# A macaron decoder step on one core: the first norm's two first tiles multiply unnormalised rows, and every weight chunk's high part is multiplied before its low part

## What was changed

The first norm takes the form of the other two. The first two tiles multiply x * gain * (1 + scale) with no root, pair by pair, in halves of 266 columns; PE's list has the products of pair g directly behind the turning back of group g. ACT copies both results to z_up, POOL scales them, and silu and product of this pair are done behind the loop's first tile (position 4 of the first turn). Normalised rows are made behind the raw ones as PE frees each row block, and chunk 3 is split among them. The first modulation group comes ahead of the sums of squares on PE. On SP the up-projection chunks 0 and 1 go ahead of modulation chunk 5 instead of 8. Everywhere else, `product` and `modulation` wait for the high part alone, run all products with it, then wait for the low part and run those with it; only a tile whose rows are still being made keeps the old order. New semaphores (fz_*) and shifted counts go with it. The diff, cut; of ACT's and DVE's new functions and ACT's list the new lines alone stand:

```diff
-                elif c == 8:
+                elif c == 5:
...
+            for n in range(PRE):
+                scaled(1 + n, 0, n, T_FFI1, 0, z_up, S_XN1)
...
-                pe.wait_ge(w_lo_ready, c_expr + 1)
+                pe.wait_ge(w_lo_ready if ready is not None else w_hi_ready, c_expr + 1)
                 if first and not (isinstance(t_half, int) and t_half == 0):
                     pe.wait_ge(evac[t % 2], t_half)
                 out = big[t % 2]
                 wh, wl = w_h[c % RING], w_l[c % RING]
+                if ready is None:
+                    for i in range(n):
+                        w = slice(i * P, (i + 1) * P)
+                        for b in (xh, xl):
+                            for hf in range(2):
+                                nc.tensor.matmul(out[:, hf, 0:HALF], wh[:, w],
+                                                 b[:, k0 + i, hf * HALF:(hf + 1) * HALF],
+                                                 start=first and i == 0 and b is xh, stop=False)
+                    pe.wait_ge(w_lo_ready, c_expr + 1)
+                    for i in range(n):
+                        w = slice(i * P, (i + 1) * P)
+                        for hf in range(2):
+                            ins = nc.tensor.matmul(out[:, hf, 0:HALF], wl[:, w],
+                                                   xh[:, k0 + i, hf * HALF:(hf + 1) * HALF],
+                                                   start=False, stop=last and i == n - 1)
+                    ins.then_inc(chunk_done, 1)
+                    return
...
-                pe.wait_ge(w_lo_ready, c_expr + 1)
-                for kt in range(KT):
-                    for s, w in enumerate((w_h[c % RING], w_l[c % RING])):
+                for s, (ready, w) in enumerate(((w_hi_ready, w_h[c % RING]), (w_lo_ready, w_l[c % RING]))):
+                    pe.wait_ge(ready, c_expr + 1)
+                    for kt in range(KT):
...
-                        pe.wait_ge(lo_ready, S_XN1 + 3 * g + 2 + kt % 2)
+                        pe.wait_ge(fz_lo, kt + 1)
                         w = slice(kt * P, (kt + 1) * P)
                         for s, (a, b) in enumerate(((wh, xn_h), (wh, xn_l), (wl, xn_h))):
                             for hf in range(2):
-                                ins = nc.tensor.matmul(big[t][:, hf, 0:HALF], a[:, w],
-                                                       b[:, kt, hf * HALF:(hf + 1) * HALF],
+                                ins = nc.tensor.matmul(big[t][:, hf, 0:ZH], a[:, w],
+                                                       b[:, kt, hf * ZH:(hf + 1) * ZH],
                                                        start=kt == 0 and s == 0, stop=kt == KT - 1 and s == 2)
-                    if g == KT // 2 - 1:
-                        ins.then_inc(chunk_done, 1)
+                        if kt == KT - 1:
+                            ins.then_inc(chunk_done, 1)
+                        elif t == 1:
+                            ins.then_inc(fz_free, 1)
...
-                                    ready=xn_split if k == 0 and not first else None)
+                                    ready=xn_split if k == (FIRST_PAIR_AT if k0 else -1 if first else 0) else None)
...
+            first_back(0)
+            first_rows(4)
             first_sums()
-            for c in range(4, 6):
-                first_rows(c)
-            first_back(0)
+            first_rows(5)
+            first_products(0)
+            first_rows(6)
+            first_rows(7)
+            first_back(1)
+            first_rows(8)
             first_spread()
-            for c in range(6, 10):
-                first_rows(c)
-            first_back(1)
-            for c in range(10, 12):
-                first_rows(c)
-            first_products(0)
+            first_rows(9)
+            first_products(1)
+            first_rows(10)
+            first_rows(11)
             first_back(2)
-            for c in range(12, 14):
-                first_rows(c)
-            first_products(1)
-            for c in range(14, 16):
-                first_rows(c)
+            first_rows(12)
+            first_rows(13)
+            first_products(2)
+            first_rows(14)
+            first_rows(15)
             first_back(3)
             first_rows(16)
-            first_products(2)
+            first_products(3)
             first_back(4)
-            first_products(3)
...
+            def first_raw(g):
                 pair = slice(2 * g, 2 * g + 2)
+                shifts = mod[:, 4 * g:4 * g + 4, :].rearrange("p (k a) n -> p k a n", a=2)[:, :, 1, :]
+                act.wait_ge(fz_gain, g + 1)
+                A(xn_h[:, pair, T:T + NB + 1], shifts, ACT.Copy).then_inc(fz_shift, 1)
+                act.wait_ge(fz_rows, g + 1)
+                A(xn_h[:, pair, NP_:T], ys[:, pair, :], ACT.Copy)
                 for kt in (2 * g, 2 * g + 1):
+                    A(xn_h[:, kt, 0:NP_], x[:, kt, 0:NP_], ACT.Identity, scale=gain[:, kt, 0:1]).then_inc(fz_hi, 1)
+
+            def first_prompt(kt):
+                act.wait_ge(nrm_ready, kt + 1)
+                if kt < KT - 1:
+                    act.wait_ge(fz_free, kt + 1)
+                else:
+                    act.wait_ge(chunk_done, C_FFI1 + PRE)
+                A(xn_h[:, kt, 0:NP_], tb[kt % 4][:, 0:NP_], ACT.Identity, bias=mod[:, 2 * kt + 1, 0:1]).then_inc(hi_ready, 1)
+
+            def first_samples(n):
+                kts = slice(n * KT // 2, (n + 1) * KT // 2)
+                act.wait_ge(src_ready, 1)
+                if n == 0:
+                    act.wait_ge(fz_free, KT // 2)
+                else:
+                    act.wait_ge(chunk_done, C_FFI1 + PRE)
+                A(xn_h[:, kts, NP_:T], ys[:, kts, :], ACT.Copy).then_inc(hi_ready, 1)
+
+            def first_copy(n):
+                act.wait_ge(chunk_done, C_FFI1 + n + 1)
+                A(two(z_tile(z_up, n)), big[n][:, :, 0:ZH], ACT.Copy).then_inc(evac[n], 1)
+
+            act.wait_ge(pad_zero, 2)
             first_take(0)
+            split(C_FFI1, C_FFI1, arrivals(C_FFI1))
+            first_raw(0)
+            split(C_FFI1 + 1, C_FFI1 + 1, arrivals(C_FFI1 + 1))
             act.wait_ge(job_done, 1)
             A(rroot[:, 0:CH + 1], bank[B_SUMS][:, 0:CH + 1], ACT.Sqrt, bias=eps_t[:, :], scale=1.0 / D
               ).then_inc(root_taken, 1)
             first_take(1)
+            first_raw(1)
+            act.wait_ge(job_done, 2)
+            A(z_root(z_up), bank[B_RSTD][:, 0:NP_], ACT.Copy).then_inc(taken[B_RSTD], 1)
             first_take(2)
+            first_raw(2)
+            first_prompt(0)
+            first_prompt(1)
             first_take(3)
             split(C_FFI1 + 2, C_FFI1 + 2, arrivals(C_FFI1 + 2))
+            first_raw(3)
+            first_prompt(2)
             first_take(4)
+            first_samples(0)
+            first_copy(0)
+            split(C_FFI1 + 3, C_FFI1 + 3, arrivals(C_FFI1 + 3))
+            for kt in range(3, 6):
+                first_prompt(kt)
+            first_copy(1)
+            first_samples(1)
+            first_prompt(6)
+            first_prompt(7)
             ffn(C_FFI1, T_FFI1, UP1, UP1_LOOPS, S_HID1, KT, 0)
...
+            def first_gain(g):
                 pair = slice(2 * g, 2 * g + 2)
                 both = mod[:, 4 * g:4 * g + 4, :].rearrange("p (k a) n -> p k a n", a=2)
+                V.scalar_tensor_tensor(gain[:, pair, :], both[:, :, 0, :], 1.0,
+                                       vec[:, V_G1, pair].unsqueeze(2).broadcast_to([P, 2, NB + 1]),
+                                       ALU.add, ALU.mult).then_inc(fz_gain, 1)
+                dve.wait_ge(fz_gain, g + 1)
+                V.tensor_tensor(ys[:, pair, :], x[:, pair, NP_:T], gain[:, pair, 1:], ALU.mult).then_inc(fz_rows, 1)
+
+            def first_raw(g):
+                pair = slice(2 * g, 2 * g + 2)
+                shifts = mod[:, 4 * g:4 * g + 4, :].rearrange("p (k a) n -> p k a n", a=2)[:, :, 1, :]
+                dve.wait_ge(fz_shift, g + 1)
+                V.tensor_tensor(xn_l[:, pair, T:T + NB + 1], shifts, xn_h[:, pair, T:T + NB + 1], ALU.subtract)
                 for kt in (2 * g, 2 * g + 1):
+                    dve.wait_ge(fz_hi, kt + 1)
+                    if kt % 2 == 0:
+                        dve.wait_ge(fz_rows, g + 1)
+                        V.tensor_tensor(xn_l[:, pair, NP_:T], ys[:, pair, :], xn_h[:, pair, NP_:T], ALU.subtract)
+                    V.scalar_tensor_tensor(xn_l[:, kt, 0:NP_], x[:, kt, 0:NP_], gain[:, kt, 0:1], xn_h[:, kt, 0:NP_],
+                                           ALU.mult, ALU.subtract).then_inc(fz_lo, 1)
+
+            def first_prompt(kt):
+                if kt >= 4:
+                    dve.wait_ge(lo_ready, S_XN1 + LOW_AT[kt - 4] + 1)
+                V.scalar_tensor_tensor(tb[kt % 4][:, 0:NP_], x[:, kt, 0:NP_], gain[:, kt, 0:1], z_root(z_up),
+                                       ALU.mult, ALU.mult).then_inc(nrm_ready, 1)
+
+            def first_low(kt):
```

(93 more changed lines are left out.)

109 lines of the change are left out of this document (39 added, 70 removed).

## What the kernel has to compute

```python
def _rms(x, gain):
    return x32 * lax.rsqrt(jnp.mean(x32 * x32, axis=-1, keepdims=True) + EPS) * gain
def _rms_mod(x, gain, shift, scale):
    return _rms(x, gain) * (1.0 + scale) + shift
def _swiglu(x, w_in, w_out):
    g, u = jnp.split(x @ w_in, 2, axis=-1)
    return (silu(g) * u) @ w_out
mod = silu(c) @ w_ada + b_ada        # 9 x 1024 values for each of 9 conditioning rows
x = x + 0.5 * ga1 * _swiglu(_rms_mod(x, g1, sh1, sc1), wf1i, wf1o)
```

## Baseline

| | us |
|---|---|
| median of 3 runs | 1447.16 (1446.06 to 1447.4) |
| profiled execution | 1447.3 |
| its span, first to last instruction | 1445.5 |
| PE busy in the span | 1411.6 |
| DVE busy | 727.6 |
| ACT busy | 560.3 |
| POOL busy | 74.1 |

### Profiler output for the unedited kernel

How to read it: one execution, slowest core, us unless ns; L and a number is a source line. 1 busy time by engine, 2 the same in 40 slices (tenths; PEclk the granted TensorE clock), 3 DMA queues, 4 the chain that set the end, 5 groups by cost and what they waited for, 6 DMA issues and landing times.

```text
span 1445.5 us, 29322 instructions
## 1 busy us (share of the span) xinstructions
PE 1411.6 (98%) x11956; PEld 1378.5 (95%) x11956; DVE 727.6 (50%) x1253; ACT 560.3 (39%) x819; POOL 74.1 (5%) x148
## 2 busy tenths in 40 slices
PE   5999999999999999999999999999999999999997
PEld 4899999999999999999998989999999999999997
DVE  4645454445443676674475666744663333333333
ACT  4534443444232478723444435432452232222221
POOL 1000000000000020000012212200010000000000
PEclk9999999999999999999999999999999999999999
DMA  9455555545323422223253525433222322322331
GB/s 372 129 163 163 155 168 164 161 158 160 110 80 105 139 74 88 74 93 106 78 155 117 173 82 168 151 91 88 88 88 89 98 89 87 95 90 82 94 91 60
DMA packets 50743, 174.04 MB, mean 120 GB/s; under 512 B 6737, under 2 KB 8849, under 8 KB 50289
## 3 DMA queue, kind: packets, MB, share of 16 engines
q1 hardware_dynamic: 44352, 151.68, 33.7%
q0 software_dynamic: 6032, 19.25, 4.1%
q10 hardware_dynamic: 288, 2.13, 0.4%
HBM read 161.28 MB, written 11.75 MB: 120 GB/s over the span
## 4 chain that ended last, share of the span: by engine, by line
PE 88%; DVE 6%; ACT 3%; issue 1%; DMA 1%; POOL 0%; SPq 0%; DVEq 0%; ACTq 0%; POOLq 0%
PE big L629 76%; PE bank L647 2%; DVE w_l L1457 1%; PE bank L958 1%; PE bank L967 1%; PE big L696 1%; PE bank L973 1%; PE big L716 1%; DMA adaw<-w_ada 1%; DVE xn_l L1537 1%; PE bank L991 1%; PE bank L926 1%; PE bank L945 0%; PE bank L762 0%; ACT w_h L1035 0%
## 5 line engine op out<-in xcount | busy, mean ns | idle before, releaser
L1457 DVE TENSOR_TENSOR w_l<-raw,w_h 128x1024 fp32r<-128x1024 f32 (+2 forms) x272 | 321.4, 1186 | 352.2 <-ACT w_h L1036 347.8
L629 PE MATMUL big<-xn_h,w_h 128*128 128x260 f32 x2224 | 452.2, 285 | 5.0 <-DVE w_l L1457 4.4
L629 PE MATMUL big<-xn_l,w_h 128*128 128x260 f32 x2224 | 450.1, 283 | 0.0
L629 PE MATMUL big<-xn_h,w_l 128*128 128x260 f32 x2224 | 447.4, 282 | 0.0
L1036 ACT ACTIVATE w_h<-raw 128x1024 fp32r<-128x1024 f32 (+2 forms) x272 | 276.2, 1020 | 233.8 <-PE big L629 232.4
L629 PEld LDWEIGHTS big<-xn_h,w_h 128*128 128x128 f32 x2224 | 343.0, 188 | 9.5 <-issue 4.5
L629 PEld LDWEIGHTS big<-xn_h,w_l 128*128 128x128 f32 x2224 | 344.7, 189 | 0.0
L629 PEld LDWEIGHTS big<-xn_l,w_h 128*128 128x128 f32 x2224 | 342.6, 188 | 0.0
L629 PE MATMUL big<-hid_h,w_h 128*128 128x260 f32 x660 | 133.3, 283 | 0.0
L629 PE MATMUL big<-hid_h,w_l 128*128 128x260 f32 x660 | 132.7, 282 | 0.0
L629 PE MATMUL big<-hid_l,w_h 128*128 128x260 f32 x660 | 132.7, 282 | 0.0
(11 more groups left out here) (364 smaller groups left out, 1508.6 us busy)
## 6 DMA issues: line engine op xcount, KB each, us to landing
raw<-ff_in SPq DMA_DIRECT2D x88, 512.0 KB, 3.6
raw<-w_mix SPq DMA_DIRECT2D x81, 512.0 KB, 3.7
raw<-w_ada SPq DMA_DIRECT2D x55, 512.0 KB, 3.7
raw<-ff_out SPq DMA_DIRECT2D x32, 512.0 KB, 3.5
adaw<-w_ada SPq DMA_DIRECT2D x17, 512.0 KB, 14.2
cst_c<-st_C POOLq DMA_DIRECT2D x32, 256.0 KB, 4.2
o_Cs<-cst_c POOLq DMA_DIRECT2D x32, 256.0 KB, 3.3
raw<-ff_out SPq DMA_DIRECT2D x16, 384.0 KB, 3.2
```

Of the source, the lines that this page charges most:

```text
L629: ins = nc.tensor.matmul(out[:, hf, 0:HALF], a[:, w], b[:, k0 + i, hf * HALF:(hf + 1) * HALF], start=first and i == 0 and s == 0, stop=las ...
L1457: V.tensor_tensor(w_l[c % RING][:, from_:width], raw[:, c % RING, from_:width], w_h[c % RING][:, from_:width], ALU.subtract).then_inc(w_lo ...
```

## A guess before measuring

PE, busy 98% of the span, bounds the kernel; its start is a relay with DVE and ACT. Start +11.1 (3.3 + 5.8 + 2.0) less 6.4 gives +4.7: 1447.3 + 4.7 = 1452.0 us, range 1446.5 to 1457.

## Measured

Run time stayed within half a per cent, up by 0.22%.

The changed kernel takes 1449.82 us (median; 1448.76 to 1450.62) against 1446.56 for the kernel before on the same chip: a ratio of 1.0022, with a 95% interval of 1.0015 to 1.0030. It is 3.3 us slower; 4.7 us were forecast. The profiled execution of after takes 1449.35 us with a span of 1447.6.

What follows compares the result with a forecast made beforehand.

Steps and rivals of the forecast that it cites:

- First products: Start of the kernel: pair 0 needs no root, so its products start near 22.4 instead of 32.03, 9.6 us earlier.
- The rounds: Pairs of the first norm: transposes directly ahead of their products make a round 8.8 us against 6.0; last pair at 49.4.
- Rival (b): First norm's rounds bound by PE's own work, DVE and ACT needing under 2 us per pair: -8.4, 1439 us; chance 0.11.
- The clock in the first products: First pair: PE idles for chunk 5 just ahead, so one clock fall, 1.7 us; last pair at 51.1, +3.3 us.
- The tail: Last pair's start to first loop tile: DVE's backlog delays chunk 4's low half; 12.1 us, 5.8 more than now.
- The bound by ACT alone: Last pair to first loop tile if DVE had no backlog: ACT's work still makes it 8.9 us, 2.6 more.
- The table load: On ACT before chunk 4's split: 1.28 us; the skill's extra 1.38 us drain, estimated at 0.6 more, left out.
- Later clock falls: PE idling ahead of third pair, fourth pair and first loop tile: 0 to 5.1 us, 2.0 taken, mainly for that tile.
- (a): The clock holds everywhere, so the start costs +7.4: +1.0, 1448.3 us; chance 0.24 together with (d).
- (d): Start as forecast, but DVE's backlog before the first loop tile smaller, +2.6: +1.5, 1449 us; chance 0.24 with (a).
- High parts first: Loops and mixer: PE no longer waits for low halves; 4.3 us in first FFN, two mixer waits, second FFN's 1.2: -6.4.
- Rival (c): Computing with high halves first gains nothing, added waits or order costing what stalls gave: +11.1, 1458 us; chance 0.07.

Runs made afterwards that it cites:

- the relay: Changed kernel with the turning back of group g + 1 ahead of the products of pair g again, ACT's and DVE's work moved to match: 1445.23 us, ratio 0.9995.
- the tail: Changed kernel with chunk 4 split earlier, on ACT before the last normalised rows and table load, on DVE before the last four remainders: 1443.59 us, ratio 0.9985.
- the first norm alone: Changed kernel with the old `product` and `modulation`, so only the new first norm differs from the kernel before: 1459.67 us, ratio 1.0093.
- the experiment that removes them alone: Kernel before, old matmul order, waiting for the high half at the head and the low half at its first use: 1440.77 us, ratio 0.9963.

## Afterwards

### Why the prediction came out

**First products: the number right, one wait wrong.** They come 9.55 us earlier, 9.6 forecast. DVE has the raw remainder ready when PE is through with chunk 5, as was said. But PE did not wait for that chunk: it was issued at 5.98 and took 13.7 us to land, so it was there at 19.7, and PE came to it at 20.33 straight from the sums of squares, without idle. That the number fits so closely is in part luck.

**The rounds: right, and shown.** Rounds of 8.82 and 9.21 us against 8.8 and 9.4, with the three waits for raw remainders that were named (0.85, 2.20 and 3.07). Turning one order back in PE's list gives 6.23 us. Rival (b) falls: its condition, less than 2 us of DVE and ACT work per pair, was not met (3.2, 3.2 and 3.6 us from the end of the turning back to the products of pairs 1, 2 and 3), and even with the relay the new norm is slower than the old one.

**The clock in the first products: the effect right, cause and size wrong.** The step took 1.7 us for a fall behind an idle stretch. There was no idle stretch, and no fall: PE had not yet left the lower level. The row products ahead of the pair take 1.08 us for 16, those at 29.17 take 0.64, and the pair runs at 0.222 us for 266 columns, which is 1.2 GHz, against 0.124 in the second pair. The trace of before had shown this already. The 32 row products at 18.92 took 1.93 us, at a granted clock that reads 1.00 (columns as in the earlier trace rows):

```profile
18.00:20.00 2.00, 2.00 (x27) 1.00 1.03 412
```

The cost is 11.1 - 8.8 = 2.3 us. The rule that the prediction quoted, "TensorE: Matmul & The Clock Gate" of the Trainium skill, What's actually happening, had it right here: the throttled state is where PE starts, and spare work released it.

**The tail: the mechanism right, 1 us short.** The tail is 13.2 us, 12.1 forecast, 6.3 before. Two terms of the list were too small. The first is the wait for ACT's copy of tile 0: with the last pair at the low clock, the products of that tile take 2.80 us (50.48 to 53.28), ACT copies it at 53.52, and DVE waits 1.74 us for the high rows behind the copy where 1.0 was taken. In the kernel with spare matmuls ahead of the first loop tile the clock fell later within the last pair; there tile 0 took 1.86 us, DVE waited 0.90, and the tail is 12.4 us (51.63 to 64.02). The second is the low half of chunk 4 itself, 1.89 us where its two successors take 1.22:

```profile
L1533 DVE TENSOR_TENSOR w_l<-raw,w_h x3: 1216/1217/1892, 61.7 to 64.7; 128x1024 fp32r<-128x1024 f32 x3
```

```profile
61.28 1.26 POOL L525 TENSOR_TENSOR z_up<-z_up 128x512 f32<-128x512 f32 x1 [54.94 <-DVE xn_l L1815]
62.52 1.18 POOL L526 TENSOR_TENSOR z_up<-z_up,rs 128x8 f32<-128x8 f32 x1
```

POOL's scaling, which the prediction put at nothing, began 0.46 us before it, and POOL's own 128x8 operation took 1.18 us there and 0.20 later, at 67.01. In the kernel with chunk 4 split earlier, the low half of chunk 4 stands ahead of POOL's scaling and takes 1.22 us, and the next one, 0.47 us into the scaling, takes 1.90. No run moved the scaling alone, so it is not shown to be the cause.

The bound by ACT alone (8.9) was too low: it left out the high rows 3 to 5, which ACT began at 54.98, as the products ended at 55.01. ACT's list ends only 0.5 us ahead of DVE's, and the kernel that gains 4.7 us at the tile has the split moved on both. By the trace a move on DVE alone would have gained about 0.5 us, an estimate from the 0.5 us between the two lists. The idle in front of the loop tile was forecast at about 4 us and is 4.58.

The table load: ACT's next instruction starts at 60.07, 0.02 us behind it (58.77 + 1.28 = 60.05). The drain of about 1.38 us in the Trainium skill, "ScalarE: Activation LUTs", What ACT_TABLE_LOAD costs, does not show here either. With it the high half would have come near 62.6, behind DVE's 61.74, and the tail would be longer. The 0.6 us that the prediction gave for this does not follow from its own sums, where ACT's 8.9 and 1.38 make 10.3, under DVE's 12.1.

**Later clock falls: right.** 2.0 forecast, mainly for the first loop tile; 1.7 found there. The third pair kept its pace behind 2.20 us of idle (3.12 us from 41.27 to 44.39). Behind the same 2.20 us it ran slow in three other kernels (4.65, 4.63 and 4.60 us: the tail and both kernels with spare matmuls), so the length of the idle time alone does not tell whether the clock falls. The start in all cost 12.4 us in the trace, 13.3 by the medians of the first norm alone, against 11.1: the first pair 0.6 more than its price, the tail 1.1 more. It lies inside the bounds of 7.4 to 14.2. Rivals (a) and (d) fall with it: the clock did not hold, and DVE's backlog was no smaller than counted.

**High parts first: the sign right, the term mis-sized by 3.6 us.** The stalls were 6.4 by forecast and 5.5 by the experiment that removes them alone. The step failed at "the number and size of matmuls stay": from that it did not follow that their pace stays. The new order saves about 0.018 us in each of some 204 tiles' worth of matmuls, 3.7 us by these tiles and 3.8 by the medians. A gain that small per tile has no row of its own; it could have been bounded only by saying that a re-ordering may change the pace of 10,000 matmuls either way. Rival (c), which had it cost something, was the one bound on that side and was given no partner on the other.

**The sum.** +13.3 - 10.0 = +3.3 where +11.1 - 6.4 = +4.7 was forecast. The sign and the time were right partly by luck: two terms that were too small, by 2.2 and by 3.6 us, stood against each other.

### What to carry to other kernels

When a hand-written start works as a relay, ask of every list what the other engines do while this one works. Putting the consumer of a pair directly behind its producer, rather than one pair later, made the first products 4.8 us earlier (11.32 against 16.08 us from PE's first matmul) and the last pair 4.6 us later (40.46 against 35.85). A split operand should be waited for half by half, and its matmuls grouped by half: this part of the change was worth 10 us by itself, and was hidden behind a new first norm that cost 13. Two changes that come together should be timed apart, since their sum looked like a small loss.

### What the runs showed of the hardware

- A run of matmuls of 260 columns goes 0.018 us per 48 faster (5.748 against 5.766 us) when all products with one weight buffer come before all with the other. The pages of before and after both show 11956 weight loads, one for each matmul. The cause is open.
- A wait on a semaphore between the two halves of a tile, long met, costs nothing that shows: 5.748 us a tile with it and without it.
- The granted clock of the profile read 1.00 in 22 to 24 us while PE ran at half pace (0.222 us for 266 columns). In these traces it shows later falls (0.50 to 0.60), not the low level that PE starts at; there the distance of matmuls must be read.
- Spare matmuls that nobody reads paid for themselves at both places where PE was about to idle or had not started: 1.4 and 2.0 us by the medians, with intervals that overlap those of the change, and 1.7 us in the one tile and 2.25 in the one pair by the traces.
- In seven of the traces the DVE operation on 128 by 1024 values that began 0.45 to 0.47 us into POOL's scaling took 1.89 to 1.91 us, where it takes 1.22 without POOL. That POOL is the cause was not tested by itself.
